# Stick-breaking attention: how and where the 16 oldest keys' values and the last scores are computed

## What was changed

The edge's values are made as one plain float32 product of the 16 columns of x with the float32 value weights, still in their load slots. The eight slices of the contraction go in turn to four groups of 32 columns of TensorE's array, so that four partial sums stand in four groups of 32 partitions of a bank; this is done behind the first value tile, and the value weights' slots are released only then. GpSimd copies the edge's keys eight times, so that its scores, softplus, sums and probabilities run over 128 partitions, and the last weighing adds the four partial sums. The edge's scores go behind the third slice of the last value tile (number 7), that tile's key sums behind the sixth. The ninth value tile is gone, and the edge's key sums stand between the first and second branch product.

```diff
+SCORES_BEHIND, SUM_BEHIND = 2, 5
...
@@ -170,6 +172,10 @@
     order = use_order(s)
     for name in [n for n in order if n[0] in ("key", "value")]:
         i = order.index(name)
+        if name[0] == "value":
+            order.pop(i)
+            order.insert(order.index(("tile", 0)), name)
+            continue
...
-    LOW = 32
-    assert EDGE <= LOW
+    COPIES = P // EDGE
+    GROUP = 32
+    GROUPS = P // GROUP
+    assert COPIES * EDGE == P and EDGE <= GROUP and KC % GROUPS == 0
...
+    def copied(edge):
+
+        return edge.unsqueeze(1).broadcast_to([edge.shape[0], COPIES, EDGE])
+
+    def in_copies(tile):
+
+        return tile.rearrange("p (c t) -> p c t", t=EDGE)
...
-        neg_edge = take("neg_edge", [EDGE, EDGE], f32r)
+        neg_edge = take("neg_edge", [EDGE, P], f32r)
...
+        edge_keys = place("edge_keys", [P, HEADS, P], R_ATT + 5 * TILE)
+        edge_values = place("edge_values", [P, HEADS, P], R_ATT + 5 * TILE + size([P, HEADS, P]))
...
-        edge_low = place("edge_low", [P, s.ATTW], R_PAST + 2 * size([P, HEADS, P]))
-
-        edge_pair = place("edge_pair", [P, KC, LOW + EDGE], R_PAST + 3 * size([P, HEADS, P]), f32r)
...
+        edge_x = place("edge_x", [P, KC, GROUP], R_PAST + PAST_SIZE - size([P, KC, GROUP]))
...
-                return v_mm, n + 1
-            if kind in ("key", "value"):
+                return v_mm, min(n, NT - 2) + 1
+            if kind == "value":
+                return edge_mm, 1
...
-                    e.tensor_copy(edge_pair[:, :, 0:LOW], first_hi[:, :, 0:LOW])
-                    e.tensor_copy(edge_pair[:, :, LOW:LOW + EDGE], first_lo[:, :, 0:EDGE]).then_inc(edge_done, 1)
+                    e.memset(edge_x[:, :, EDGE:GROUP], 0.0)
+                    e.tensor_copy(edge_x[:, :, 0:EDGE], past(PARTS)[:, :, 0:EDGE]).then_inc(edge_x_done, 1)
...
+            e.wait_ge(*freed(unit_of(("key", HEADS - 1, s.KEY_CHUNKS[HEADS - 1] - 1))))
+            for h in range(HEADS):
+                ins = e.tensor_copy(in_copies(edge_keys[:, h, :]), copied(keys[:, h, 0:EDGE]))
+            ins.then_inc(edge_keys_done, 1)
...
-                edge = rstd[:, 0:P]
                 others = rstd[:, EDGE:WIN].rearrange("p (i t) -> p i t", t=P)
                 e.wait_ge(consts_set, 4)
                 e.wait_ge(rstd_done, PARTS + 1)
-                e.tensor_tensor(diagonals[:, 0, :], edge, ident[:, :], ALU.mult)
+                e.tensor_tensor(in_copies(diagonals[:, 0, :]), copied(rstd[:, 0:EDGE]), in_copies(ident[:, :]), ALU.mult)
...
-            def add_total(i):
+            def add_z_row(i):
 
                 row = sp[i % 3][last_row(i), :, :]
                 e.wait_ge(sp_done, i + 1)
                 e.wait_ge(z_row_done, i - 1)
                 e.tensor_tensor(row, row, z_row[(i - 1) % 2][last_row(i), :, :], ALU.add).then_inc(z_row_added, 1)
+
+            def add_u_row(i):
+
+                row = sp[i % 3][last_row(i), :, :]
...
-            for i in range(NT):
+            def value_evac(i):
+
                 e.wait_ge(v_mm, i + 1)
                 if i >= 2:
 
                     e.wait_ge(att_mm, i - 1)
                 if i == 0:
                     e.wait_ge(cols_done, 1)
-                if i < NT - 1:
-                    tile = NT - 1 - i
-                    e.tensor_scalar(values[i % 2][:, :, :].rearrange("p h d -> p (h d)"), psum[:, V_BANKS[i % 2], :],
-                                    rstd_cols[:, tile:tile + 1], None, ALU.mult).then_inc(v_evac, 1)
-                else:
-
-                    edge_values = values[i % 2][0:EDGE, :, :].rearrange("p h d -> p (h d)")
-                    low_values = edge_low[0:EDGE, :]
-                    e.tensor_copy(low_values, psum[LOW:LOW + EDGE, V_BANKS[i % 2], :]).then_inc(edge_low_done, 1)
-                    e.wait_ge(edge_low_done, 1)
-                    e.tensor_tensor(edge_values, psum[0:EDGE, V_BANKS[i % 2], :], low_values, ALU.add)\
-                        .then_inc(edge_sum_done, 1)
-                    e.wait_ge(edge_sum_done, 1)
-                    e.tensor_scalar(edge_values, edge_values, rstd_cols[0:EDGE, 0:1], None, ALU.mult)\
-                        .then_inc(v_evac, 1)
-                if i + 1 < NT:
-                    softplus(i + 1)
-                    if i >= 1:
-                        add_total(i + 1)
-                    sp_low(i + 1)
+                tile = NT - 1 - i
+                e.tensor_scalar(values[i % 2][:, :, :].rearrange("p h d -> p (h d)"), psum[:, V_BANKS[i % 2], :],
+                                rstd_cols[:, tile:tile + 1], None, ALU.mult).then_inc(v_evac, 1)
+
+            for i in range(NT - 1):
+                if i < NT - 2:
+                    value_evac(i)
+                softplus(i + 1)
+                if i >= 1:
+                    add_z_row(i + 1)
+                if i == NT - 2:
+                    value_evac(i)
+                if i >= 1:
+                    add_u_row(i + 1)
+                sp_low(i + 1)
+                if i == 0:
+
+                    e.wait_ge(edge_mm, 1)
+                    e.tensor_scalar(edge_values[:, :, :].rearrange("p h d -> p (h d)"), psum[:, EDGE_BANK, :],
+                                    rstd_cols[:, 0:1], None, ALU.mult).then_inc(edge_evac, 1)
...
@@ -1318,8 +1350,11 @@
                         e.wait_ge(*bank_freed(Z_BANKS[i] + bank))
                 if i >= 2:
                     e.wait_ge(prob_done, i - 1)
+                if i == NT - 1:
+                    e.wait_ge(edge_keys_done, 1)
                 for h in range(HEADS):
-                    last = e.matmul(head_at(Z_BANKS[i % 2], h)[0:keys_in(i)], keys[:, h, stored_keys(i)], q[:, h, :],
+                    stored = edge_keys[:, h, :] if i == NT - 1 else keys[:, h, stored_keys(i)]
+                    last = e.matmul(head_at(Z_BANKS[i % 2], h), stored, q[:, h, :],
...
-                if i == NT - 1:
-
-                    e.wait_ge(edge_done, 1)
-                    for k in range(KC):
-                        e.matmul(psum[0:LOW + EDGE, V_BANKS[i % 2], :], edge_pair[:, k, :], wv_hi[:, k, :],
-                                 start=k == 0, stop=False, skip_group_check=True)
-                    for k in range(KC):
-                        last = e.matmul(psum[0:EDGE, V_BANKS[i % 2], :], edge_pair[:, k, 0:EDGE], wv_lo[:, k, :],
-                                        start=False, stop=k == KC - 1, skip_group_check=True)
-                    last.then_inc(v_mm, 1)
-                    return
                 for k in range(KC):
                     last = passes(psum[:, V_BANKS[i % 2], :],
                                   (window(0, a, first, P)[:, k, :], window(1, a, first, P)[:, k, :]),
                                   (wv_hi[:, k, :], wv_lo[:, k, :]), k == 0, k == KC - 1)
+                    if i == NT - 2 and k == SCORES_BEHIND:
+                        scores(i + 1)
+                    if i == NT - 2 and k == SUM_BEHIND:
+                        sum_keys(i)
                 last.then_inc(v_mm, 1)
+
+            def edge_value():
+
+                e.wait_ge(edge_x_done, 1)
+                e.wait_ge(std_done, PARTS + 1)
+                for k in range(KC):
+                    g0 = k % GROUPS * GROUP
+                    w = raw_of(("value", k // 2))[:, :, :].rearrange("p (r k) n -> p r (k n)", r=2)
+                    last = e.matmul(psum[g0:g0 + GROUP, EDGE_BANK, :], edge_x[:, k, :], w[:, k % 2, :],
+                                    start=k < GROUPS, stop=k >= KC - GROUPS, skip_group_check=True,
+                                    tile_position=(0, g0))
+                last.then_inc(edge_mm, 1)
...
-                counted = neg_tri if i < 2 else neg_edge if i == NT - 1 else neg_last
-                pairs = [(counted[rows], sp_hi[i % 2][rows]), (counted[rows], sp_lo[i % 2][rows])]
+                counted = (neg_tri if i < 2 else neg_edge if i == NT - 1 else neg_last)[rows, :]
+                pairs = [(counted, sp_hi[i % 2][rows]), (counted, sp_lo[i % 2][rows])]
...
@@ -1403,24 +1443,28 @@
                     e.wait_ge(prob_masked, MASKED.index(i) + 1)
                 else:
                     e.wait_ge(prob_done, i + 1)
-                e.wait_ge(v_evac, i + 1)
+                if i < NT - 1:
+                    e.wait_ge(v_evac, i + 1)
                 if i == 0:
                     e.wait_ge(std_cv_done, 1)
+                    e.wait_ge(edge_evac, 1)
+                stored = edge_values if i == NT - 1 else values[i % 2]
                 for h in range(HEADS):
-                    last = e.matmul(head_at(ATT_BANK, h), values[i % 2][0:keys_in(i), h, :],
-                                    prob[i % 2][0:keys_in(i), h, :],
+                    last = e.matmul(head_at(ATT_BANK, h), stored[:, h, :], prob[i % 2][:, h, :],
                                     start=i == 0 and h % (HEADS // 2) == 0, stop=i == NT - 1, skip_group_check=True)
                 last.then_inc(att_mm, 1)
 
-            for i in range(NT):
```

(52 more changed lines are left out.)

## What the kernel has to compute

```python
D_MODEL, N_META, BLOCK, ATT_HEADS, HEAD_DIM = 1024, 16, 128, 4, 128

def stick_breaking_attention(q, k, v):
    ...
    z = jnp.einsum("bhqd,bhkd->bhqk", qb, kp[:, :, :kl])
    valid = (kpos[None, :] < qpos[:, None]) & (kpos[None, :] >= META_PAD)
    log_keep = jnp.where(valid, jax.nn.log_sigmoid(-z), 0.0)
    ...
    # log_keep_after: sum of log_keep over all later keys
    a = jnp.where(valid, jnp.exp(z + log_keep + log_keep_after), 0.0)
    outs.append(jnp.einsum("bhqk,bhkd->bhqd", a, vp[:, :, :kl]))
    ...

def reference(x, meta, norm1, w_in, ...):
    h = jnp.concatenate([meta, x], axis=1)
    proj = rms_norm(h, norm1) @ w_in      # conv, pool, q, k, v, three gates
    mixed = g0 * conv_module(...) + g1 * pool_mixer(...) + g2 * (attention @ w_attn_out)
    h = h + mixed @ w_o
    h = h + gated_conv_mlp(rms_norm(h, norm2), w_up, ffn_dw_w, ffn_dw_b, w_down)
    return rms_norm(h, final_norm)[:, N_META:]
```

## Baseline

| what | before |
|---|---|
| median of 3 runs | 352.34 us (351.91 to 353.3) |
| profiled execution, its own time | 351.76 us |
| its span on the slowest core (core 6; all: 347.9 to 350.0 us) | 350.0 us |
| TensorE matmul busy | 342.5 us, 98% of the span |
| VectorE, ScalarE, GpSimd busy | 177.6, 152.6, 87.1 us |
| chain that ended last | PE 93%, DMA 3%, SP's queue 2%, ScalarE 1% |
| granted TensorE clock, mean | 0.996 to 1.0 on all cores |

### Profiler output for the unedited kernel

One profiled execution on the slowest core, in us unless ns is written; L12 is line 12 of the kernel. 1 busy time (PEld: TensorE's weight loads), 2 busy tenths in 40 slices (PEclk: granted clock), 3 DMA queues, 4 the chain that ended last, 5 costly groups with the idle time before them and its releaser, 6 DMA issues.

```text
span 350.0 us, 6307 instructions; the slowest of 8 cores (347.9 to 350.0 us)
## 1 busy us (share of the span) xinstructions
PE 342.5 (98%) x2546; PEld 323.7 (92%) x2546; DVE 177.6 (51%) x391; ACT 152.6 (44%) x279; POOL 87.1 (25%) x75
## 2 busy tenths in 40 slices
PE   8999999999999999999999999999999999999993
PEld 8899999999999988888887999999999999999992
DVE  1365898999723323544445541066444344334442
ACT  1245645203225826555444003386544444444534
POOL 3020553305322201000000211154434423443320
PEclk9999999999999999999999999999999999999998
DMA  7999999773357125333100999988999999990001
GB/s 165 313 350 314 348 309 326 216 229 124 115 180 239 64 86 212 122 123 120 63 0 22 253 325 348 349 299 250 302 323 324 306 317 305 328 338 8 3 0 60
DMA packets 20765, 74.16 MB, mean 212 GB/s; under 512 B 2304, under 2 KB 2560, under 8 KB 20352
## 3 DMA queue, kind: packets, MB, share of 16 engines
q1 hardware_dynamic: 20592, 73.50, 65.0%
q10 hardware_dynamic: 144, 0.26, 0.2%
HBM read 73.22 MB, written 0.52 MB: 211 GB/s over the span
## 4 chain that ended last, share of the span: by engine, by line
PE 93%; DMA 3%; SPq 2%; ACT 1%; issue 0%; DVE 0%; ACTq 0%
PE psum L1506 25%; PE psum L1277 16%; PE psum L1244 9%; PE psum L1246 9%; PE psum L1245 9%; PE psum L1480 4%; PE psum L1525 3%; PE psum L1531 3%; PE psum L1527 3%; DMA raw<-weights 3%; PE psum L1410 2%; PE psum L1322 2%; PE psum L1452 2%; PE psum L1396 1%; PE psum L1439 1%; SPq L622 1%
## 5 line engine op out<-in xcount | busy, mean ns | idle before, releaser
L1506 PEld LDWEIGHTS psum<-hn_normed,raw 128*128 128x128 f32 x672 | 78.7, 190 | 1.7
L1506 PE MATMUL psum<-hn_normed,raw 128*128 128x130 f32 x672 | 79.2, 275 | 0.0
L607 POOL TENSOR_TENSOR slab_lo<-raw,slab_hi 128x768 fp32r<-128x768 f32 x24 | 43.6, 1816 | 68.0 <-ACT slab_hi L886 68.0
L1277 PE MATMUL psum<-xg,raw 128*128 128x130 f32 (+2 forms) x368 | 46.6, 281 | 1.1 <-DMA raw<-weights 1.0
L1277 PEld LDWEIGHTS psum<-xg,raw 128*128 128x128 f32 x368 | 44.4, 191 | 1.9 <-DMA raw<-weights 1.8
L1206 DVE SCALAR_TENSOR_TENSOR acc<-psum,cols,acc 128x128 f32<-128x128 f32 x48 | 16.8, 350 | 47.5 <-ACT acc L917 47.5
L917 ACT ACTIVATE acc<-psum,cols 128x128 f32<-128x128 f32 x48 | 19.3, 452 | 30.3 <-PE psum L1506 30.1
L1244 PE MATMUL psum<-x_hi,wk_hi 128*128 128x256 f32 (+1 forms) x80 | 25.1, 314 | 0.0
L886 ACT ACTIVATE slab_hi<-raw 128x1024 fp32r<-128x1024 f32 x24 | 24.9, 1042 | 0.0
L1245 PE MATMUL psum<-x_lo,wk_hi 128*128 128x256 f32 (+1 forms) x80 | 24.3, 304 | 0.0
L1246 PE MATMUL psum<-x_hi,wk_lo 128*128 128x256 f32 (+1 forms) x80 | 24.3, 303 | 0.0
(11 more groups left out here) (201 smaller groups left out, 689.0 us busy)
## 6 DMA issues: line engine op xcount, KB each, us to landing
raw<-weights SPq DMA_DIRECT2D x114, 512.0 KB, 6.3
early_raw<-weights SPq DMA_DIRECT2D x13, 512.0 KB, 13.7
x_past<-x_past SPq DMA_DIRECT2D x2, 1024.0 KB, 16.1
raw<-weights SPq DMA_DIRECT2D x6, 256.0 KB, 7.5
x_past<-x_past SPq DMA_DIRECT2D x1, 1088.0 KB, 19.7
final_g<-final_norm SPq DMA_DIRECT2D x1, 512.0 KB, 5.7
x_past<-x_past SPq DMA_DIRECT2D x1, 384.0 KB, 10.8
own_block<-x_own SPq DMA_DIRECT2D x1, 324.0 KB, 3.6
```

The source lines that it names most:

```text
L607: e.tensor_tensor(slab_lo[j % SPLITS][:, part], raw_of(("down", j))[:, :, :].rearrange("p k n -> p (k n)")[:, part], slab_hi[j % SPLITS][: ...
L1277: last = e.matmul(psum[:, unit_bank(u), 0:TC - t0], w[:, k, :], xg[:, k, t0:TC], start=k == 0, stop=k == KC - 1)
L1506: last = e.matmul(psum[:, UP_BANKS[j % 3] + which, 0:T], w[:, k, :], normed[:, k, :], start=k == 0, stop=k == KC - 1)
```

## Forecast, written ahead of the run

TensorE, busy for 98% of the span, was taken to set the end. 352.34 less 3.4 at the last stretch plus 3.6 for the early float32 product gave 352.5 us, range 350.3 to 354.0.

## Measured

The kernel needs nearly the same time, 0.44% less.

| what | before | after |
|---|---|---|
| median of 22 runs each | 352.19 us | 350.68 us |
| time of the changed kernel over that of before | | 0.9956, 95% interval 0.9945 to 0.9966 |
| profiled execution, its own time | 351.76 us | 351.44 us |
| its span on the slowest core | 350.0 us | 349.7 us |
| TensorE, VectorE, ScalarE, GpSimd busy | 342.5, 177.6, 152.6, 87.1 us | 341.5, 177.4, 152.6, 88.6 us |

The change makes the kernel 0.44% faster, about 1.5 us. Some executions, of this kernel and of the others, ran with a lower granted clock on one or both dies; the ratios leave them out, the medians hold them.

What follows compares the result with a forecast made beforehand.

Steps and rivals of the forecast that it cites:

- What bounds the kernel: Whole kernel: TensorE, busy for 98% of the span, sets the end through its work and the waits around the change.
- The end: Value tile 7 to first attention branch product: edge's values go, softplus chain starts earlier; about 14.6 us, 3.4 us less.
- The float32 product: Edge's early value product on TensorE: eight products of two instructions, 0.40 us each, adding 3.6 us with no wait hiding it.
- nine steps: Early float32 product: only neighbouring products in different column groups overlap, nine times 0.40 us, 3.6 us.
- the order of starts: Early float32 product: instruction starts assumed to keep their order, so only neighbouring products overlap, 3.6 us.
- The sum: Whole kernel: 352.34 less 3.4 at the last stretch plus 3.6 for the early float32 product, 352.5 us.
- full overlap: Early float32 product: all four column groups overlap, 1.6 us, kernel at 350.5 us; no chance of its own given.
- the middle one: Early float32 product: the case taken, only neighbouring products overlap, 3.6 us, kernel at 352.5 us.
- The side effects: GpSimd's copies of keys and the later release of four weight slots fall where there is slack; no time added.

## Review

### Why the prediction was wrong

The main cause of the measured 1.5 us: the last stretch, from value tile 7 to the first attention branch product, went from 18.01 to 14.50 us, and the early float32 product that pays for it lengthened its stretch by only 2.06 us, because four column groups of TensorE work side by side. With the product in the array's full width TensorE was busy with it for 7.0 us in place of 1.9, and the kernel took 355.6 us, 0.75% more than before; with the product made early in its old form, the float32r parts, its stretch grew by 3.71 us and the kernel took 0.9989 (0.9977 to 1.0001) of before.

- **What bounds the kernel.** The prediction held that TensorE's work and waits around the change set the end. That was right: the stages differ by 1.57 us and the measured times by 1.5, and the work behind them took 154.9 to 155.2 us in both.
- **The end.** Forecast: 3.4 us less, a stretch of 14.6 us, with the edge's softplus chain ending near 10.4 us. Measured: 3.51 us less, 14.50 us, the chain ending at 10.40 us. Three parts make it up. With the product gone from the end and the old order kept, with added products that hold the clock, the stretch was 17.13 us: 0.88 us less than 18.01 for a block of 3.8 us that left, since that block had covered the chain. The new order gave the other 2.63 us. With the last scores and tile 7's key sums inside the value product the chain ends earlier, and the edge's key sums start 10.45 us into the stretch in place of 12.29: 1.84 us. One branch product now stands ahead of those sums, where TensorE would wait, and not behind them: 0.79 us. The two were not run apart; the split is read from the starts of the key sums.
- **The float32 product: the step that failed.** The prediction took 0.40 us an instruction, near the 0.43 measured, but held that starts keep the program's order and that therefore only neighbouring products overlap: nine steps, 3.6 us. It took 1.85 us, four waves of four instructions. So the failed step is the order of starts, which made the term 3.6 us where the product took 1.85 and lengthened its stretch by 2.06. With slices 0 and 1 in the first group, 2 and 3 in the second and so on, in which order in the program would have meant 13 steps, it took 1.87 us, and four instructions started within the first tenth of a microsecond. With all eight in one group it took 6.98 us, so instructions of one group do not overlap. So each group goes through its own instructions one after the other, and does not wait for those of others. The Trainium skill, "TensorE: Matmul & The Clock Gate", section "The mechanism", says that matmuls start and end strictly in program order; the run with pairs of slices in one group differs, 1.87 us where program order gives 13 steps of 0.43 us, about 5.5 us, and the measurement decides. The Trainium skill, "TensorEngine Tiling (Array Packing)", section "Theoretical Speedup", gives up to 4 times for a dimension of at most 32; this case has 3.8 times (6.98 over 1.85 us).
- **The remaining 0.2 us of the product.** The stretch that holds it grew by 2.06 us, not by 1.85. The scores ahead of it run from 129.91 to 130.90, 0.99 us, where such scores take 0.81 us in both kernels when other products follow (178.01 to 178.81 after). That is 0.18 us; the key sums behind the product add the other 0.03. It is not all the price of column groups: with the float32 product in full width behind them the scores took 0.89 us, and with all of it in one group 0.99. What in it costs was not tried.
- **The sum.** 352.34 - 3.4 + 3.6 gave 0.2 us more than before, the wrong way; with the measured terms it is 3.51 and 0.12 off and 2.06 on, 1.57 us less. The prediction had named full overlap as a case, at 350.5 us, and that case came true: 350.68 us measured. That the two are so close is in part luck: the product cost 2.06 us in place of the 1.6 of that case, and against it the end gave 0.11 us more, the tiles between 0.12, and the median of before was 352.19 in place of 352.34. The case had been weighed below the middle one on an assumption about order for which no row spoke.
- **The side effects.** GpSimd's copies of keys (1.5 us in all) and the later release of the value slots made TensorE wait nowhere, as forecast.

One more finding: the price of a wait can be more than its length. With the early product but the old order of scores and sums TensorE waited 1.63 and 1.44 us, and then the granted clock fell, on the slowest core to 0.59 on the mean over the next 8.3 us. The last stretch took 18.8 to 20.4 us there, against 17.13 when the waits were filled and the clock stayed at full. The waits were the same on all eight cores, so the spread of 1.6 us is that of the clock, and no run shows what sets it. The edge's value products at the end of the kernel before had been doing two jobs that its busy time doesn't tell apart: work, and cover for the chain beside it.

### What to carry to other kernels

A product with few output rows and a long contraction can be cut along the contraction into column groups, if the reader of its result sums the partial results anyway: here 16 float32 instructions cost 1.85 us in place of 6.98, and even the split into float32r parts took 3.8 us. Before work is taken off the end of a chain, look for what it covers: 3.8 us of work taken away gave 0.88 us, and the rest came only when the chain beside it was started earlier and a branch product was put into its wait. An order that leaves TensorE idle should be judged by a run, or with the idle time filled, as the clock may fall behind it.

### What the runs showed of the hardware

- Instructions in different column groups overlap without regard to the program's order: 16 in 1.87 us with pairs of slices in one group, 16 in 1.85 us in turn, 16 in 6.98 us in one group. The three times run to the start of the next instruction.
- A float32 instruction of 512 columns takes as long with a stationary of 32 columns, all in one group, as with one of 128: TensorE is busy for 7.05 and 7.03 us with 16 of them.
- Two waits of TensorE of 1.63 and 1.44 us close together were followed by a granted clock of 0.59 (mean over 8.3 us); with the same waits filled by 13 small products it stayed at 1.00.
